# A hybrid decoder layer on one core: new opening, output weights in row halves, expert loads among the mixer's chunks

## The diff under test

It does these things:

- The small vectors (norm scale, convolution, biases) are loaded on ScalarE's queue; the first half chunk is loaded in two row halves right behind `x` on SyncE's.
- TensorE runs 14 matmuls on ones before anything else. ScalarE takes half of the squares of `x`. The tokens' first tile is transposed before the second is scaled. The parts of the first half chunk and of `xn` are rounded in smaller steps, two of the four low parts of `xn` on GpSimd, and `xnH` lies elsewhere.
- `w_out` comes in two row halves, so that all four products use chunk 18 first and then chunk 19.
- Expert load 2 (counted from 0) is issued once attention is done, 3 when chunk 13 is used, 4 when chunk 15 is used; 6 and 7 when the first row half of `w_out` is used. Slots 5 and 8 change places.
- The first four expert chunks, not two, hold both experts' rows of one k, and each frees its slot by itself.
- In front of the router the order of VectorE's work changes, and ScalarE takes both squares of the second token tile.

```diff
-FIRST_SLOT_OF = [(10, 6, 5, 8, 7, 2, 0, 3, 1, 4, 9)[n % DEPTH] ...]
+FIRST_SLOT_OF = [(10, 6, 8, 5, 7, 2, 0, 3, 1, 4, 9)[n % DEPTH] ...]
-FINE_TO = 2
+FINE_TO = 4
+        xnH = place("xnH", LOW_X * SLOT + SLOT // 2, [P, DC, T])
-        xnH = place("xnH", ROWS[1] * ROW, [P, DC, T])
 # which product frees a chunk of the mixer
-            b, before_ = use(U_O + 2 + n - CH_O if n >= CH_O else U_X + 2 * n + 1)
+            if n == CH_O:
+                eng.wait_ge(out_half, 1)
+                return
+            b, before_ = use(U_O + 3 if n > CH_O else U_X + 2 * n + 1)
 # SyncE: opening
-            rows(PV_N1, ...) ... rows(PV_N2, ...)          # eight loads, now on act.dma_start
+            for part in range(2):
+                sp_.dma_start(chunk(0)[:, part * 4:part * 4 + 4, 0:2 * P],
+                              w_in[0][part * NB:(part + 1) * NB, X0:X0 + 2 * P]...).then_inc(first_in[part], 16)
 # SyncE: end of the mixer
-            for first, w in ((CH_AP, w_attn_proj), (CH_RP, w_rec_proj), (CH_O, w_out)):
-                for j in range(2):
-                    mix_chunk(first + j, w[0][:, j * NB:(j + 1) * NB])
-
+            mix_chunk(CH_AP, w_attn_proj[0][:, 0:NB])
+            sp_.wait_ge(attn_ready, PAIRS)
+            next_expert_load(3)
+            load_biases(sp_, slice(0, 2))
+            mix_chunk(CH_AP + 1, w_attn_proj[0][:, NB:D])
+            mix_chunk(CH_RP, w_rec_proj[0][:, 0:NB])
             wait_mix_chunk_used(sp_, CH_AP - 1)
             next_expert_load(4)
-            wait_mix_chunk_used(sp_, CH_AP + 1)
-            load_biases(sp_, slice(0, 2))
-            next_expert_load(5)
+            mix_chunk(CH_RP + 1, w_rec_proj[0][:, NB:D])
+            for j in range(2):
+                n = CH_O + j
+                wait_mix_chunk_used(sp_, n - RAW)
+                sp_.dma_start(chunk(n)..., w_out[0][j * NB:(j + 1) * NB, :]...).then_inc(slot_full[n % RAW], 16)
+                if j == 0:
+                    wait_mix_chunk_used(sp_, CH_AP + 1)
+                    next_expert_load(5)
             wait_mix_chunk_used(sp_, CH_RP + 1)
             next_expert_load(6)
             wait_mix_chunk_used(sp_, CH_O)
             next_expert_load(8)
 # GpSimd
+            for n in (2, 3):
+                pool.wait_ge(xnH_ready, n + 1)
+                pl.tensor_tensor(xnL[:, c, :], xnT[:, c, :], xnH[:, c, :], ALU.subtract).then_inc(xnL_by_pool, 1)
 # TensorE
+            pe.wait_ge(warm_ready, 1)
+            for n in range(14):
+                mm(bank[7][:, :], ones[:], ones[:, 0:1].to_broadcast([P, NB]), start=True, stop=True)
-            for n in range(4):
-                ... token_rows(bank[b], (mergedH, mergedL), t, CH_O + half, merged_ready, ...)
+            for part in range(2):
+                for n in range(4):
+                    ... elif n == 3: transposed2(0, 0); transposed2(0, 1)      # part 1
+                    for j in range(4):
+                        k = 4 * part + j
+                        ... last = mm3(bank[b][:, :], (mergedH[:, k, ...], mergedL[:, k, ...]), w, ...)
+                if part == 0:
+                    last.then_inc(out_half, 1)
 # VectorE in front of the router
+            v.tensor_tensor(rw, rw, pvT...)
             inv_rms(1, 0)
+            x1(1, 0)
             for h in range(2):
                 xn2_out(0, h)
-            x1(1, 0)
-            x1_square(1, 0)
-            xn2_product(0)
-            v.tensor_tensor(rw, rw, pvT...)
             x1(1, 1)
+            xn2_product(0)
+            dve.wait_ge(square_by_scalar, 2)
+            mean_square(1)
             xn2_product(1)
-            dve.wait_ge(square_by_scalar, 1)
-            mean_square(1)
             choose(0)
```

More of the change, by code:

```diff
@@ L82 @@
 SLOT_OF = [(5, 7, 2, 6, 0, 3, 1, 4)[n % SLOTS] for n in range(TWO)]
-FIRST_SLOT_OF = [(10, 6, 5, 8, 7, 2, 0, 3, 1, 4, 9)[n % DEPTH] for n in range(EP * PAIR_CHUNKS)]
+FIRST_SLOT_OF = [(10, 6, 8, 5, 7, 2, 0, 3, 1, 4, 9)[n % DEPTH] for n in range(EP * PAIR_CHUNKS)]
 U_XNT, U_X, U_Q, U_K, U_V, U_Y, U_AP, U_RP, U_O, U_XNT2 = 0, 4, 8, 12, 16, 20, 32, 36, 40, 44
@@ L234, in build @@
         wbd_in, rw_in, rb_in, norms_in, final_in = sem("wbd_in"), sem("rw_in"), sem("rb_in"), sem("norms_in"), sem("final_in")
-        first_in = sem("first_in")
+        first_in, first_low, xnL_by_pool = [sem("first0_in"), sem("first1_in")], sem("first_low"), sem("xnL_by_pool")
+        warm_ready, square_of_x = sem("warm_ready"), sem("square_of_x")
         bias_in, bias_ready, b2_used = sem("bias_in"), sem("bias_ready"), sem("b2_used")
@@ L251, in build @@
         logits_full, pos_full = sem("logits_full"), sem("pos_full")
+        out_half = sem("out_half")
         hidden_full, y_full = sem("hidden_full"), sem("y_full")
@@ L298, in wait_mix_chunk_used @@
         def wait_mix_chunk_used(eng, n):
-            b, before_ = use(U_O + 2 + n - CH_O if n >= CH_O else U_X + 2 * n + 1)
+            if n == CH_O:
+                eng.wait_ge(out_half, 1)
+                return
+            b, before_ = use(U_O + 3 if n > CH_O else U_X + 2 * n + 1)
             eng.wait_ge(full[b], before_ + 1)
         def wait_mix_half_used(eng, n, h):
-            if CH_V <= n < CH_V + 2:
+            if CH_V <= n < CH_V + 2 or n >= CH_O - 2:
                 wait_mix_chunk_used(eng, n)
@@ L342, in half_cols, with half_chunk @@
             return slice(u % 2 * 2 * P, (u % 2 + 1) * 2 * P)
+        def half_chunk(chunk_, u, parts=slice(0, 2)):
+            if u // 2 < CH_O:
+                k = slice(parts.start * DC // 2, parts.stop * DC // 2)
+                return chunk_[:, k, half_cols(u)]
+            k = slice(u % 2 * 2 + parts.start, u % 2 * 2 + parts.stop)
+            return chunk_.rearrange("p k n -> p (k n)").rearrange("p (k n) -> p k n", k=4)[:, k, :]
         HALF_CHUNKS = 2 * MIX_CHUNKS
@@ L370, in _ @@
                 sp_.dma_start(xs[:, t, :], x[0][t * P:(t + 1) * P, :]).then_inc(x_in[t], 16)
[L373 to L383, removed]
+            for part in range(2):
+                sp_.dma_start(chunk(0)[:, part * 4:part * 4 + 4, 0:2 * P],
+                              w_in[0][part * NB:(part + 1) * NB, X0:X0 + 2 * P].rearrange("(k p) n -> p k n", p=P)) \
+                   .then_inc(first_in[part], 16)
             sp_.dma_start(wf, w_in[0][:, F0:F0 + HEADS].rearrange("(k p) h -> p k h", p=P)).then_inc(wf_in, 16)
@@ L390, in mix_chunk @@
                 if n == 0:
[L391 to L394, removed]
+                    cols = slice(2 * P, NB)
+                    sp_.dma_start(chunk(0)[:, :, cols], src[:, cols].rearrange("(k p) n -> p k n", p=P)) \
+                       .then_inc(slot_full[0], 16)
                     return
@@ L533, in _ @@
                                           w[0].rearrange("(c b) i j -> b i c j", b=2)[b]).then_inc(wbd_in, 16)
-            for first, w in ((CH_AP, w_attn_proj), (CH_RP, w_rec_proj), (CH_O, w_out)):
-                for j in range(2):
-                    mix_chunk(first + j, w[0][:, j * NB:(j + 1) * NB])
+            mix_chunk(CH_AP, w_attn_proj[0][:, 0:NB])
[4 more added lines that the diff above has]
+            mix_chunk(CH_RP, w_rec_proj[0][:, 0:NB])
             wait_mix_chunk_used(sp_, CH_AP - 1)
             next_expert_load(4)
-            wait_mix_chunk_used(sp_, CH_AP + 1)
-            load_biases(sp_, slice(0, 2))
-            next_expert_load(5)
+            mix_chunk(CH_RP + 1, w_rec_proj[0][:, NB:D])
+            for j in range(2):
+                n = CH_O + j
+                wait_mix_chunk_used(sp_, n - RAW)
+                sp_.dma_start(chunk(n).rearrange("p k n -> p (k n)").rearrange("p (k n) -> p k n", k=4),
+                              w_out[0][j * NB:(j + 1) * NB, :].rearrange("(k p) n -> p k n", p=P)) \
+                   .then_inc(slot_full[n % RAW], 16)
+                if j == 0:
+                    wait_mix_chunk_used(sp_, CH_AP + 1)
+                    next_expert_load(5)
             wait_mix_chunk_used(sp_, CH_RP + 1)
@@ L568, in _ @@
             pl = nc.gpsimd
+            pl.memset(ones[:], 1.0).then_inc(warm_ready, 1)
             link(pl.memset(ident[:], 0.0))
@@ L576, in _ @@
             pl.memset(xp[:, :, 0:CONV - 1], 0.0).then_inc(xp_zero, 1)
-            pl.memset(zero[:], 0.0)
-            pl.memset(ones[:], 1.0).then_inc(consts_ready, 1)
+            pl.memset(zero[:], 0.0).then_inc(consts_ready, 1)
             link(pl.memset(causal[:], 0.0))
@@ L590, in _ @@
                              pattern=[[1, P]], channel_multiplier=-1).then_inc(consts_ready, 1)
+            for n in (2, 3):
+                c = slice(2 * n, 2 * n + 2)
+                pool.wait_ge(xnH_ready, n + 1)
+                pl.tensor_tensor(xnL[:, c, :], xnT[:, c, :], xnH[:, c, :], ALU.subtract).then_inc(xnL_by_pool, 1)
             def gelu_square(n):
@@ L658, in _ @@
             tr(bank[5][:, 0:PV_ROWS], pv[:, :], ident[0:PV_ROWS, 0:PV_ROWS]).then_inc(pv_full, 1)
-            def transposed(n0, src):
```

(119 more changed lines are left out.)

3 lines of the change are left out of this document (removed).

## The computation

```python
# x (1, 256, 1024) fp32; 16 heads of 64; 32 experts, top 4, hidden 1024
def reference(...):
    xn = rmsnorm(x, norm1_scale)
    proj = xn @ w_in                                # (256, 7184)
    q, k, v, f_logit, x_rec, y_rec, g_logits = split(proj)
    attn = forgetting_attention(q, k, v, log_sigmoid(f_logit + f_bias))   # causal, decayed
    rec = rg_lru(causal_dwconv(x_rec, conv_w, conv_b), ...) * gelu(y_rec)
    g_attn, g_rec = split(sigmoid(g_logits + gate_bias))
    merged = g_attn * (attn @ w_attn_proj) + g_rec * (rec @ w_rec_proj)
    x = x + merged @ w_out
    xn = rmsnorm(x, norm2_scale)
    top4 experts of (xn @ router_w + router_b), gates = softmax of their logits
    x = x + sum over the 4: gate * (clamped_swiglu(xn @ w1[e] + b1[e]) @ w2[e] + b2[e])
    return rmsnorm(x, final_norm_scale)
```

## Baseline

| | before |
|---|---|
| median of 3 runs | 1214.08 us |
| the profiled execution's own time | 1214.08 us |
| its span | 1212.3 us |
| PE busy | 1125.0 us (93%) |
| DVE, ACT busy | 395.1, 269.9 us |
| moved by DMA | 449.86 MB |
| GB/s in most slices after the eighth | 425 to 430 |
| PE idle before L963 (expert W1) | 35.7 and 25.7 us, mostly for the DMA of `moe_w` |

### One profiled run, no edit

One profiled execution on the slowest core, in us unless ns is written; L12 is line 12 of the kernel. 1 busy time (PEld: TensorE's weight loads), 2 busy tenths in 40 slices (PEclk: granted clock), 3 DMA queues, 4 the chain that ended last, 5 costly groups with the idle time before them and its releaser, 6 DMA issues.

```text
span 1212.3 us, 14542 instructions
## 1 busy us (share of the span) xinstructions
PE 1125.0 (93%) x6023; PEld 602.2 (50%) x6024; DVE 395.1 (33%) x686; ACT 269.9 (22%) x453; POOL 73.8 (6%) x69
## 2 busy tenths in 40 slices
PE   6999999999999999998898988898898989898997
PEld 5998999986434344343434343433343434343432
DVE  5997765665221222111111111111111122121212
ACT  6566665333101021110101010101010102020102
POOL 1000014200000000000000000000000000000000
PEclk9999999999999999999999999999999999999999
DMA  8536354589999999999999999999999999999995
GB/s 264 209 140 250 112 194 142 207 364 376 426 425 428 427 427 425 428 426 429 426 429 426 428 426 429 427 426 427 427 427 427 427 426 427 427 428 427 427 422 210
DMA packets 56655, 449.86 MB, mean 371 GB/s; under 512 B 8176, under 2 KB 10320, under 8 KB 30992
## 3 DMA queue, kind: packets, MB, share of 16 engines
q1 hardware_dynamic: 54976, 447.74, 89.0%
q10 hardware_dynamic: 1616, 1.20, 0.3%
HBM read 447.87 MB, written 1.05 MB: 370 GB/s over the span
## 4 chain that ended last, share of the span: by engine, by line
issue 78%; PE 17%; POOL 2%; DVE 1%; ACT 1%; DMA 0%; POOLq 0%; ACTq 0%; SPq 0%; DVEq 0%
PE bank L649 4%; PE bank L651 4%; PE bank L650 4%; POOL arena L632 2%; PE bank L1022 1%; PE bank L718 1%; PE bank L760 0%; PE bank L770 0%; PE bank L782 0%; PE bank L680 0%; DMA arena<-in_x 0%; PE bank L668 0%; PE bank L755 0%; DVE arena L1359 0%; POOL recL L614 0%
## 5 line engine op out<-in xcount | busy, mean ns | idle before, releaser
L963 PE MATMUL bank<-ring,arena 128*64 128x512 f32 x1168 | 349.2, 606 | 35.7 <-DMA ring<-in_moe_w 24.2
L963 PE MATMUL bank<-arena 128*64 128x512 f32 x880 | 285.7, 609 | 25.7 <-DMA arena<-in_moe_w 15.5
L963 PEld LDWEIGHTS bank<-ring,arena 128*64 128x64 f32 x1168 | 111.4, 139 | 193.8 <-issue 193.7
L963 PEld LDWEIGHTS bank<-arena 128*64 128x64 f32 x880 | 90.7, 140 | 149.8 <-issue 149.5
L1022 PE MATMUL bank<-arena 128*64 128x512 f32 x544 | 161.7, 597 | 0.0
L1022 PE MATMUL bank<-ring,arena 128*64 128x512 f32 x480 | 147.5, 597 | 0.0
L1303 ACT ACTIVATE arena<-arena 128x512 f32<-128x512 f32 x32 | 20.2, 630 | 525.7 <-DVE arena L1742 525.7
L1764 DVE SCALAR_TENSOR_TENSOR yL<-bank,slot_gate,yH 128x512 fp32r<-128x512 f32 x31 | 23.3, 751 | 288.6 <-ACT yH L1318 288.6
L649 PE MATMUL bank<-xnH,high_w 128*128 128x256 f32 x384 | 111.4, 290 | 0.0
L650 PE MATMUL bank<-xnL,high_w 128*128 128x256 f32 x384 | 108.6, 283 | 0.0
L651 PE MATMUL bank<-xnH,low_w 128*128 128x256 f32 x384 | 108.6, 283 | 0.0
(11 more groups left out here) (246 smaller groups left out, 1084.3 us busy)
## 6 DMA issues: line engine op xcount, KB each, us to landing
ring<-in_moe_w SPq DMA_DIRECT2D x103, 2048.0 KB, 40.9
arena<-in_moe_w SPq DMA_DIRECT2D x89, 2048.0 KB, 40.8
ring<-in_w_in SPq DMA_DIRECT2D x13, 2048.0 KB, 8.2
ring<-in_w_attn_proj SPq DMA_DIRECT2D x2, 2048.0 KB, 7.9
ring<-in_w_rec_proj SPq DMA_DIRECT2D x2, 2048.0 KB, 7.8
ring<-in_w_out SPq DMA_DIRECT2D x2, 2048.0 KB, 8.3
ring<-in_w_in SPq DMA_DIRECT2D x2, 1024.0 KB, 7.0
arena<-in_x SPq DMA_DIRECT2D x2, 512.0 KB, 4.2
```

Source lines behind the costliest of these rows:

```text
L963: last = mm(H[b][s, :], xgT[:, k, s], w[e][:, b * NB:(b + 1) * NB], start=False, stop=(k == W1_CHUNKS - 1))
```

## On the chip

About level: a run takes 0.3% less time than it did.

| | before | after |
|---|---|---|
| median | 1214.18 us (15 runs, 1213.45 to 1214.9) | 1209.98 us (15 runs, 1207.97 to 1213.0) |
| ratio, 95% interval | | 0.997 (0.9963 to 0.9976) |
| span of the profiled execution | 1212.3 us | 1208.0 us |

The kernel is 4.2 us faster, and its times spread over 5.0 us where those of before spread over 1.5 us.

What follows compares the result with a forecast made beforehand. The unbroken stream of expert loads at 427 GB/s was taken as the bound. Gains of 3.3 and 3 us made 6.3 us, less 0.4 and about 1 us, given as 5.4 us: 1208.7 us, range 1206.0 to 1212.0.

Steps and rivals of the forecast that it cites:

- The bound: From the mixer's last third on, expert loads at 427 GB/s bind; only an earlier end of the unbroken stream counts.
- Loads 8 to 10 still wait for the last product, near 282 us: Output stage: loads 6 and 7 land by 279 us, 8 to 10 end near 298 us, 3.3 us earlier.
- The opening shifts the whole mixer, 3 us: Kernel's start: warmed TensorE and early transposes end the forget projection near 14 us; 3 us taken of a possible 4.
- the step taken as the pace: Opening, after the forget projection: rounding of the activations sets the pace, so 3 us of the possible 4 are taken.
- the sum of 6.3 us: Gain before deductions: 3.3 us from the expert loads at the output stage and 3 us from the opening.
- The router's chain behind the last product may grow by 0.4 us: Router, after the mixer's last product: its chain gains nothing and may lengthen by 0.4 us.
- A hole of about 1 us can open at loads 15 and 16: Expert stage: loads from 11 on wait for first expert products, so the stream further ahead can lose about 1 us.
- The strongest way to the other side: Mixer: loads among the chunks delay chunks 15 to 18 and TensorE waits some 8 us, giving 1216 us; slower 0.05.

## Afterwards

### Why the prediction was right, and which of its steps were not

The forecast was 1208.7 us (1206.0 to 1212.0) with 0.84 on faster; the kernel takes 1209.98 us, 4.2 us less than before.

**The main cause of the measured time.** The kernel is bound by a stream of 192 expert loads at 427 GB/s, and it gains what that stream gains before it becomes unbroken. From 180 to 300 us the changed kernel moves 284 GB/s instead of 264, a lead of 5.6 us; it gives back 0.9 us by 340 us and nothing after. It takes both parts of the change in the mixer. With the reordered loads alone the kernel took 1215.66 us, with the row halves of the output weights alone 1225.9 us, with both and the old opening 1210.77 us, against 1213.88 us before. Row halves let the expert loads 6 and 7 go at half of the output products (267 instead of 275.8 us) and spare TensorE two stops in the output stage, so that the last product frees load 8 2.9 us earlier (2.4 us from that stage, 0.5 us from an earlier mixer). The early loads keep the DMA engines thin around 263 us, when the router's table is fetched: it lands in 4.2 us, where with row halves alone it took 21.7 us and held TensorE for 8.2 us. That run also had the new order of VectorE's work, which asks for the table 3.3 us earlier, and its share of the 12 us that the row halves alone lost is not shown.

**The bound** was right: only an earlier end of the stream counts, and the last hole lies at the output stage. The trace after is at 427 GB/s from 340 us on, as before. The hole did not close; it moved from 270 to 280 us to 275 to 285 us (284 and 310 GB/s), which the forecast's own times for loads 6 to 8 imply.

**"Loads 8 to 10 still wait for the last product, near 282 us": missed.** Load 8 went at 279.57 us. I counted only what the earlier loads 6 and 7 bring, 3.3 us, and left the output stage at its old length. Row halves also removed the stall between 260 and 265 us (busy 3.21 of 5 us before, 5.00 after), and the four products took 23.15 instead of 25.53 us, 2.4 us less. The stall stood in the profile before, as 1.2 us of waiting for the low part of the merged branches and 0.6 us for the rounding of the weights, with some 0.5 us of lost overlap around them, and I put it at nothing.

**"The opening shifts the whole mixer, 3 us": missed.** It shifted it by 0.54 us in the profile, and with the opening undone the kernel took only 0.8 us more, within the intervals. Three things the prediction had not seen. The small vectors, issued 0.6 us earlier on another queue but beside 1 MB of weights, landed at 9.45 us instead of 7.9 us, and TensorE had to wait for them. The 14 warming matmuls ended at 6.7 us and TensorE then stood idle for 2.7 us; from 10 to 12 us the granted clock was 0.50, and the transposes took 3.57 us, as before. The forget projection ended near 16.6 us and not near 14. And the step taken as the pace was the wrong one: with the vectors back on SyncE's queue the first column product came at 14.48 us, 2.1 us earlier than in the changed kernel and 3.7 us earlier than before, but the loads behind the mixer's products only 0.5 and 1.1 us earlier. They follow the second chunk of weights, for which ScalarE waits: it lands at 20.45 us before, 19.79 us in the changed kernel and 19.37 us in that run, and the first expert load goes at 105.93, 105.38 and 104.87 us.

These two misses have opposite signs (about 2.4 us too little, about 2.5 us too much), and that is why the sum of 6.3 us came near the lead of 5.6 us. The forecast owed its accuracy here to luck. It also has a slip in its sum: the 0.4 and 1 us that it takes off 6.3 us leave 4.9 us and not 5.4 us.

**"The router's chain behind the last product may grow by 0.4 us": right in kind.** It grew by 0.6 us, from 9.53 to 10.16 us between the issue of load 8 and the first expert product, and all of it is the wait for the first routing mask, 0.79 instead of 0.16 us.

**"A hole of about 1 us can open at loads 15 and 16", behind the first expert products: right in size, and in place in part.** 0.9 us went between 300 and 340 us: 0.3 us at 315 to 320 us (400 GB/s), behind load 15 (issued at 314.14 us), and 0.6 us at 335 to 340 us (374 GB/s). With two instead of four fine chunks it was a hole of 239 GB/s at 305 to 310 us, and the kernel took 1211.51 us.

**What the prediction had no term for:** the granted clock in the router's stage. In some executions it falls to 0.50 between 283 and 285 us, behind a gap of 0.79 us in which TensorE waits for the first routing mask; the experts then start about 1.6 us later (11.75 instead of 10.16 us behind the issue of load 8, with the opening undone), and the stream, which now waits for them, ends later. In the kernel before that wait is 0.16 us, and its times spread over 1.5 us. Seven filler matmuls in that gap gave 1208.42 us and a spread of 0.7 us in 5 runs, instead of 1209.98 us and 5.0 us in 15 runs. The Trainium skill ("TensorE: Matmul & The Clock Gate", section "HAM oscillation — how this bites in real kernels") describes a kernel whose waits for loads between bursts of matmuls send the array back to the slow clock, so that the next burst begins cold. The trace agrees in kind only: the granted clock was 0.72 at 285 to 290 us, in the run with the opening undone and without the filler, but in a stage of small matmuls whose longest wait was 0.79 us, and the experts' burst behind it began at 1.00.

**The strongest way to the other side**, that the loads put among the chunks delay them until TensorE waits, came true only in small, for the reordered loads alone: the output weights landed 1.1 us later and the kernel took 1215.66 us, 1.8 us more than before. With row halves the same loads cost nothing that shows.

The 0.9 us lost from 300 to 340 us are not the clock's, which leaves the release of slots: the granted clock is 1.00 at 285 to 290 us in the profile of the changed kernel, and the one with the filled gap loses 0.8 us in the same way (406 GB/s at 315 to 320 us, 380 at 335 to 340 us).

Left open: how often the clock falls in a plain execution, and what else makes the times of the changed kernel spread over 5.0 us, where one fall costs the experts' start about 1.6 us.

### What to carry to other kernels

In a kernel bound by one long stream of loads, find the last hole before it becomes unbroken, and ask for every small load that shares the moment (here a 128 KB table) whether the bulk loads in flight will make it late; moving bulk loads earlier can be worth it mainly for the room it leaves, and issuing the small load earlier, which no run here tried, is the first thing to try. A gain measured at the first product of a stage is not one at its end: look for the next thing that must land. Once the stream is far enough ahead to wait for the compute, sub-microsecond gaps of TensorE can become part of the time, and a few matmuls without a use in them can be worth more than they cost.

### What the runs showed of the hardware

- A 128 KB load on ScalarE's queue took 4.2 us to land in the changed kernel, 5.3 us with the reordered loads alone, 14.6 us before and 21.7 us with row halves alone, by how much bulk traffic of SyncE's queue was in flight; a 512 KB load issued 0.4 us before it took 4.0, 5.0, 10.4 and 10.5 us.
- In a stage of small matmuls with one gap of 0.79 us of TensorE the granted clock fell in three profiles of four, to 0.70 to 0.79 on average from 285 to 290 us; in the one profile with the gap filled it stayed at 1.00. The kernel before has the same stage with a gap of 0.16 us, its granted clock is 1.00 there, and its times spread over only 1.5 us.
- After the warming matmuls (1.1 to 6.7 us) and 2.7 us of idle time the granted clock was 0.50 at 10 to 12 us in the profile of the changed kernel, and 1.00 in that of the kernel with the filled gap, whose opening is the same and where the idle time was 3.1 us. The first column product came at 16.62 and 15.39 us. The warming matmuls themselves took 5.68 us in the one and 4.65 us in the other: they began 0.43 us apart in both, and went over to half of that near 6 us and near 4 us.
- In the opening the column of the granted clock cannot be taken at its word. It reads 1.00 at 10 to 12 us in the kernel before, whose 16 transposes take 0.23 us each, as they do at 0.50 in the changed kernel; at full pace, in the kernel with the filled gap, 8 of them take 1.04 us. The duration of like instructions is the better sign there.
